# Moving four gate projections and a fold later in the instruction order of a one-core two-layer kernel

**Profile.** The page is one execution under the profiler, slowest core; times in us unless marked ns, Lnnn a source line. Parts: engine busy times, 40 slices in busy tenths (PEclk is TensorE's granted clock), DMA queues, the critical chain, the costliest instruction groups (busy, mean ns, idle before and its releaser), DMA issues.

```text
span 1217.2 us, 20288 instructions
## 1 busy us (share of the span) xinstructions
PE 1074.9 (88%) x8265; PEld 861.5 (71%) x8265; DVE 495.6 (41%) x975; ACT 363.9 (30%) x547; POOL 382.4 (31%) x175
## 2 busy tenths in 40 slices
PE   9999999999999999999999999886667676776776
PEld 7999899999999988797889787453333333333333
DVE  4357934601136886648864423231111111111113
ACT  4554253434447656234342103100000000000001
POOL 4867577888776774141030000000000000000000
PEclk8999899999999998999999899998888888888898
DMA  7645446556655553113121685999999999999994
GB/s 235 195 131 156 123 143 187 165 182 181 184 172 188 174 161 97 56 36 139 70 80 62 251 319 206 388 427 428 428 428 428 428 428 429 427 429 428 428 402 173
DMA packets 41553, 303.96 MB, mean 250 GB/s; under 512 B 4869, under 2 KB 5253, under 8 KB 27786
## 3 DMA queue, kind: packets, MB, share of 16 engines
q1 hardware_dynamic: 41194, 302.43, 65.5%
q10 hardware_dynamic: 288, 0.52, 0.1%
HBM read 301.89 MB, written 1.05 MB: 249 GB/s over the span
## 4 chain that ended last, share of the span: by engine, by line
PE 59%; DMA 24%; DVE 13%; issue 2%; SPq 1%; ACT 0%; DVEq 0%; ACTq 0%
DMA arena<-down 14%; PE bank L436 10%; PE bank L437 10%; PE bank L438 10%; DMA weights<-gate_up 7%; PE bank L807 7%; PE bank L1249 4%; PE bank L1266 4%; DMA arena<-gate_up 3%; DVE arena L2170 1%; PE bank L1220 1%; PE bank L1278 1%; DVE arena L2367 1%; DVE arena L2365 1%; DVE arena L1943 1%
## 5 line engine op out<-in xcount | busy, mean ns | idle before, releaser
L2742 POOL TENSOR_TENSOR rounded<-weights,rounded 128x1024 fp32r<-128x1024 f32 x152 | 368.0, 2449 | 180.6 <-ACT rounded L1343 169.3
L436 PE MATMUL bank<-rounded 128*128 128x256 f32 (+2 forms) x784 | 223.3, 285 | 0.7 <-POOL rounded L2742 0.7
L438 PE MATMUL bank<-rounded 128*128 128x256 f32 (+2 forms) x784 | 221.9, 283 | 0.0
L437 PE MATMUL bank<-rounded 128*128 128x256 f32 (+2 forms) x784 | 221.6, 283 | 0.0
L1343 ACT ACTIVATE rounded<-weights 128x1024 fp32r<-128x1024 f32 x146 | 147.2, 1052 | 86.5 <-PE bank L438 56.4
L436 PEld LDWEIGHTS bank<-rounded 128*128 128x128 f32 (+1 forms) x784 | 147.9, 189 | 2.9 <-POOL rounded L2742 1.2
L437 PEld LDWEIGHTS bank<-rounded 128*128 128x128 f32 (+1 forms) x784 | 147.4, 188 | 0.7 <-issue 0.7
L438 PEld LDWEIGHTS bank<-rounded 128*128 128x128 f32 (+1 forms) x784 | 146.9, 187 | 0.3
L436 PE MATMUL bank<-rounded,rounded 128*128 128x256 f32 (+2 forms) x456 | 133.1, 292 | 1.2 <-DVEq L2172 0.5
L437 PE MATMUL bank<-rounded,rounded 128*128 128x256 f32 (+2 forms) x456 | 131.3, 288 | 0.0
L438 PE MATMUL bank<-rounded,rounded 128*128 128x256 f32 (+2 forms) x456 | 131.3, 288 | 0.0
(11 more groups left out here) (448 smaller groups left out, 1368.8 us busy)
## 6 DMA issues: line engine op xcount, KB each, us to landing
weights<-front SPq DMA_DIRECT2D x152, 512.0 KB, 4.2
arena<-down SPq DMA_DIRECT2D x30, 2048.0 KB, 20.6
weights<-gate_up SPq DMA_DIRECT2D x28, 2048.0 KB, 33.4
arena<-gate_up SPq DMA_DIRECT2D x28, 2048.0 KB, 33.2
weights<-front SPq DMA_DIRECT2D x8, 2048.0 KB, 7.9
arena<-gate_up SPq DMA_DIRECT2D x4, 1536.0 KB, 32.9
weights<-gate_up SPq DMA_DIRECT2D x4, 1024.0 KB, 15.0
arena<-down SPq DMA_DIRECT2D x4, 1024.0 KB, 7.6
```

What stands on the lines that cost most here:

```text
L436: nc.tensor.matmul(out, a[0], b[1], start=start, stop=False)
L437: nc.tensor.matmul(out, a[0], b[0], start=False, stop=False)
L438: return nc.tensor.matmul(out, a[1], b[0], start=False, stop=stop)
L2742: nc.gpsimd.tensor_tensor(lo, raw[q % RAW], hi.bitcast(f32), ALU.subtract).then_inc(sem("w_lo"), 1)
```

**Starting point.**

| what | before |
|---|---|
| time, median of 3 runs | 1219.32 us (1218.07 to 1220.49) |
| profiled execution: its own time, its span | 1219.32 us, 1217.2 us |
| TensorE matmul busy | 1074.9 us (88%) |
| TensorE weight load busy | 861.5 us (71%) |
| VectorE, ScalarE, GpSimd busy | 495.6, 363.9, 382.4 us |
| mean granted TensorE clock | 0.942 of full speed |
| chain that ended last, by engine | PE 59%, DMA 24%, DVE 13%, issue 2% |

**Reference program.**

```python
hn = rms_norm_2(h, norm_g)
proj = hn @ w_in
f_in, qkv, z, ab, gate_f, gate_d = jnp.split(proj, points, axis=-1)
fg = f_in.reshape(bsz, seq_len, 4, 128)
f_mix = jnp.real(jnp.fft.fft2(fg, axes=(1, 3), norm="ortho"))
y_f = f_mix.reshape(bsz, seq_len, F_WIDTH) @ w_fourier
qkv = jax.nn.silu(depthwise_conv_centred(qkv, conv_w))
q, k, v = jnp.split(qkv, [QK_WIDTH, 2 * QK_WIDTH], axis=-1)      # q, k normalised per head
a_f, b_f, a_b, b_b = jnp.split(ab, 4, axis=-1)
g_f = -jnp.exp(a_log_f) * jax.nn.softplus(a_f + dt_bias_f)        # g_b, beta_b likewise
beta_f = jax.nn.sigmoid(b_f)
o = gated_delta(q, k, v, g, beta)  # both ways, chunked; needs cumsum(g) in each chunk
y_d = (rms_norm_2(o, out_norm_g) * jax.nn.silu(z)) @ w_delta
merged = jax.nn.sigmoid(gate_f) * y_f + jax.nn.sigmoid(gate_d) * y_d
out = merged @ w_out               # then the experts
```

**Change tried.**

`gf(0)` and `gf(1)` no longer stand between the projection of k3 and `gsum`: all four `gf` are issued around the units, and the Fourier matmuls come later among the units. ScalarE's sigmoids and VectorE's `fold` and `split_fourier` move accordingly, and the two blocks of `gate_f` weights come behind `v` in the weight order. No operation is added or removed.

```diff
-        FIN, K0, GF, K1, V0, V1, GF2, WF, Q0, Q1, ZB, GD, WD, WO2 = 28, 29, 30, 31, 32, 33, 34, 35, 36, 37, 38, 40, 42, 44
+        FIN, K0, K1, V0, V1, GF, WF, Q0, Q1, ZB, GD, WD, WO2 = 28, 29, 30, 31, 32, 33, 35, 36, 37, 38, 40, 42, 44
...
             turn[WK] += 6
-            def gf(j):
-                project_T([f"gf{j}"], (GF, GF2)[j // 2], hn_x, SEQ, column=j % 2 * 2 * P)
-
-            gf(0)
-            gf(1)
             pe.wait_ge(sem("gl"), 2)
             f = begin("gsum", (3,))
...
+            def gf(j):
+                project_T([f"gf{j}"], GF + j // 2, hn_x, SEQ, column=j % 2 * 2 * P)
+
...
             spread("k", 1, 2, LEN)
-            gf(2)
+            gf(0)
             pe.wait_ge(sem("k_done"), 2)
             meta_keys()
             unit(0)
-            fourier_features()
+            gf(1)
             unit(1)
-            fourier_tokens()
+            gf(2)
             unit(2)
             meta_level(0)
-            gf(3)
+            fourier_features()
             unit(3)
             to_tokens("v", 1, lambda h: v_T[1][:, h, :], 2, ((6,), (7,), (3,)))
             turn[WK] += 3
+            fourier_tokens()
+            gf(3)
             pe.wait_ge(sem("yf_split"), 2)
             wf(0)
...
-            for j in range(2): take_gf(j)
             for p, t in regions:
                 nc.scalar.activation(beta[p, t], beta[p, t], ACT.Sigmoid)
...
-            take_gf(2)
             meta_exps()
             unit_exps(0)
+            unit_exps(1)
+            take_gf(0)
+            unit_exps(2)
+            for j in (1, 2): take_gf(j)
             for i in range(2):
                 f = got(f"fa{i}")
...
-            unit_exps(1)
-            unit_exps(2)
             unit_exps(3)
             tokens("v", 1)
             take_gf(3)
...
-            nc.vector.memset(f_even[:, :, MIDDLE + 1:], 0.0)
-            link(nc.vector.memset(f_odd[:, :, P:MIDDLE + 1], 0.0))
-            for g in range(4): fold(g)
             for h in range(4):
                 conv(f"k{h + 4}", kT[:, h + 4, :], "k", 12 + h, 0)
...
             meta_rows()
+            nc.vector.memset(f_even[:, :, MIDDLE + 1:], 0.0)
+            link(nc.vector.memset(f_odd[:, :, P:MIDDLE + 1], 0.0))
             unit_rows(0)
             meta_a()
+            for g in range(4): fold(g)
             unit_rows(1)
             unit_systems(0)
             unit_rows(2)
             unit_systems(1)
             meta_t(0)
-            split_fourier()
             unit_systems(2)
             unit_rows(3)
             unit_systems(3)
+            split_fourier()
...
-    gate_f = parts(w["gate_f"])
-    front += [in_halves(w["four"]), k[0], gate_f[0], k[1], v[0], v[1], gate_f[1]] + [in_halves(I["w_fourier_2"][0]), q[0], q[1]]
+    front += [in_halves(w["four"]), k[0], k[1], v[0], v[1]] + parts(w["gate_f"]) + [in_halves(I["w_fourier_2"][0]), q[0], q[1]]
```

More of the change, by code:

```diff
@@ L1598, in unit_exps, with take_gf @@
                     act.sem_inc(sem("unit_e"), 1)
+            def take_gf(j):
+                f = got(f"gf{j}")
+                link(nc.scalar.activation(y_four[:, 2 * j:2 * j + 2, :], two(f.bank), ACT.Sigmoid))
+                act.sem_inc(free[f.b], 1)
+                act.sem_inc(sem("gate_f"), 1)
             def query_exps(u):
@@ L2404, in add_out, with fold @@
                 dve.sem_inc(sem("o_b"), 1)
+            def fold(g):
+                x = f_T[:, g, :]
+                mirror = x[:, LEN - 1:MIDDLE:-1]
+                nc.vector.tensor_tensor(f_even[:, g, 1:MIDDLE], x[:, 1:MIDDLE], mirror, ALU.add)
+                nc.vector.tensor_copy(f_even[:, g, 0:MIDDLE + 1:MIDDLE], x[:, 0:MIDDLE + 1:MIDDLE])
+                nc.vector.tensor_tensor(f_odd[:, g, 0:P], x[:, 1:P + 1], mirror[:, 0:P], ALU.subtract)
+                link(nc.vector.tensor_tensor(f_odd[:, g, MIDDLE + 1:EDGE], x[:, P + 1:MIDDLE], mirror[:, P:], ALU.subtract))
+                dve.sem_inc(sem("f_T"), 1)
             def split_fourier():
```

**After the run.** Slower: a run takes 0.91% more time than it did.

| what | before | after |
|---|---|---|
| time, median | 1218.91 us (1218.07 to 1220.49) | 1229.71 us (1228.67 to 1232.68) |
| ratio, after to before | | 1.0091, 95% interval 1.0070 to 1.0112 |
| profiled execution: its own time, its span | 1219.32 us, 1217.2 us | 1229.96 us, 1228.0 us |
| mean granted TensorE clock | 0.942 | 0.938 |
| TensorE matmul busy | 1074.9 us | 1079.5 us |

The change made the kernel 10.8 us slower, by the medians and by the spans of the two profiled executions. The direction was forecast; the size was not (+6 us).

The account below looks back on a forecast made before the run. The prediction took TensorE to set the pace where the change acts. Its terms, +11.4 - 3.3 - 2.0 filled, summed to about +6 us, giving 1225.0 us, range 1220.5 to 1228.5.

Parts of the forecast that it names:

- +6 us: Whole kernel: the forecast net loss, +11.4 - 3.3 - 2.0 filled, about +6 us; slower was given 0.80.
- 11.4 us of matmuls: In front of gsum: gf0 and gf1 are about 11.4 us of TensorE time, which comes back at the units.
- passed to the end: Behind the units: the loss of about 6 us reaches the end, as q, inverses, router and expert weights wait.
- 7.7 us of standstill: In front of gsum: TensorE stands still about 7.7 us, from k3's end near 409.3 to gl's at 417.0 us.
- nothing of the change lies ahead of that chain: VectorE's chain to gl: the change leaves it alone, so gl still ends at 417.0 us.
- 3.3 us, by which VectorE is lighter without the fold: In front of k4's convolution: VectorE runs 3.3 us earlier, so about 3.3 of 3.7 us hold to the units.
- 2.0 us filled: Among the units: gf0 and gf1 fill 2.0 us, from TensorE's waits of 1.1 and 1.5 us behind unit 3.
- The strongest way to a faster kernel: Between the units: dense projections raise the clock and hide unlisted delays, 8 us or more, giving 1217 us; faster 0.10.

**Why the prediction was right in direction and too small.**

**What held.** The forecast was that gf0 and gf1, 11.4 us of matmuls, had filled a wait: TensorE would stand still in front of the sums of `gl`, gain little there, and do the two projections later as extra work. That is the main cause. TensorE stood still for 5.6 us in front of those sums (`gsum`), where it had not waited before; it reached them only 5.7 us earlier, and 11.4 us of matmuls came back later. With gf0 and gf1 put back in front of them, with their sigmoids and weights, and everything else left as the change has it, the kernel took 1218.35 us, 1.0019 of the kernel before, against 1.0091 with the change: 8.8 of the 10.8 us. These 8.8 us hold both the work that lost its cover and the late sigmoid of gf1, told below. The loss passed to the end, as forecast: what is behind the transposes of k took 661.3 us before and 661.6 us after.

**The wait was over-sized, for a reason that was not seen.** The forecast took 7.7 us of standstill from the end of `gl` in the trace before, and held that nothing of the change lies ahead of that chain. In it, one 16x16 operation of VectorE's chain lasted 2.31 us, because it could not go on until GpSimd had finished a subtraction:

```profile
414.18 2.31 DVE L2220 SCALAR_TENSOR_TENSOR arena<-arena 16x16 f32<-16x16 f32 x1
```
```profile
411.70 4.76 POOL L2742 TENSOR_TENSOR rounded<-weights,rounded 128x1024 fp32r<-128x1024 f32 x2 [2.01 <-ACT rounded L1343]
```

(VectorE, then GpSimd, before.) Something did lie ahead: without the projections no new weights are wanted there, GpSimd is idle, and the same operation takes 0.16 us after the change:

```profile
414.52 0.16 DVE L2220 SCALAR_TENSOR_TENSOR arena<-arena 16x16 f32<-16x16 f32 x1
```

With gf0 alone put back GpSimd was busy again and the operation took 2.27 us. So `gl` ended 1.8 us earlier than the forecast took it to. The Trainium skill, "SBUF — State Buffer", section "SBUF: two separate sides", says that VectorE and GpSimd share a pair of ports as an exclusive lock, which a VectorE operation with two SBUF inputs needs too when it meets a GpSimd operation that reads SBUF; the trace agrees, 2.31 us beside a running GpSimd operation and 0.16 us without one.

**What was gained up to the units was under-sized, and did not come by the step that was named.** The forecast had 3.3 us, by which VectorE is lighter without the fold. Measured: `gsum` 5.7 us earlier; 3.5 us of it given back, as the clock fell to half in the standstill and k4 and k5 ran at it; then 1.5 us gained up to the first transposes of v and 1.5 us up to unit 0. In all 5.3 us. The 3.75 us that are reached at the transposes look like the 3.3 us, but that is luck. With gf0 and gf1 back in front of `gsum` and the fold still later, TensorE came to the norms of k0 no sooner than before, and VectorE waited 2.2 us for k4's matmuls: there TensorE set the pace and not VectorE. No run left the fold where it was and moved the projections, so what the fold gave beside them isn't shown. The two gains of 1.5 us are the clock: before, its mean was 0.94 from 434 to 461 us and 0.82 from 469 to 478.5 us; after, it was 1.00 in the same places (432.5 to 458.3 and 465.8 to 473.7 us). No wait of TensorE stood just ahead of the falls, and the order of its work in these places did not change. When the gap in front of `gsum` was filled with matmuls that nobody reads, the clock was 0.94 and 0.82 there again. Why it falls in one kernel and not in another stays open, so these 3.0 us cannot be put down to the change.

**The step that failed: "2.0 us filled" among the units.** The forecast let the two projections fill 2.0 us of the waits that TensorE had behind unit 3, so that they would cost 9.4 us there. The stage from unit 0 to the first `meta_level(1)` grew from 36.60 to 51.88 us, by 15.3 us, which is 3.9 us more than the two projections themselves. The old waits of 1.5 and 1.1 us did go, but new ones came, of 2.7 and 1.1 us, and the clock fell behind them; its mean in the stage was 0.91 against 0.96. The forecast looked at what the projections could hide on TensorE and not at their other end: each also needs a bank, and a sigmoid on ScalarE to empty it. The wait of 2.7 us was for that: ScalarE had exponentials of the units in front of gf1's sigmoid and had to load its tables twice on the way, 1.28 us each by the trace. The Trainium skill, "ScalarE: Activation LUTs", section "What ACT_TABLE_LOAD costs", has the same for the load alone, about 1283 ns. With only that sigmoid moved one place earlier on ScalarE the stage took 48.04 us, that is, 36.60 + 11.4 to within 0.1 us, and the kernel 1225.21 us: by the traces nearly all of the 3.9 us are this sigmoid and the slow clock behind the wait that it caused, 1.0 us the wait and 2.8 us the clock. How much the clock adds is not fixed: in the run with the gap in front of `gsum` filled, the sigmoid was as late and its wait as long, and the stage took 48.09 us at a mean clock of 0.97, without the other new wait.

That other wait, 1.1 us in front of the second half of unit 0's rows, was still there with the sigmoid moved; the old ones that are gone made up for it. It is GpSimd once more. VectorE gives the bank for these rows free behind a 16x128 operation, which lasted 2.13 us after and 0.65 us before. VectorE after, then before, then GpSimd after:

```profile
476.11 2.13 DVE L2255 TENSOR_TENSOR arena<-arena 16x128 f32<-16x128 f32 x1
```
```profile
480.95 0.65 DVE L2268 TENSOR_TENSOR arena<-arena 16x128 f32<-16x128 f32 x1
```
```profile
473.44 7.02 POOL L2742 TENSOR_TENSOR rounded<-weights,rounded 128x1024 fp32r<-128x1024 f32 x3 [9.13 <-ACT rounded L1343]
```

These are three subtractions of 2.34 us each, and the operation ends (478.24 us) with the second of them. In the run with the filled gap it took 0.66 us and the wait was gone.

**The other side of the forecast.** The strongest way to a faster kernel was that projections between the units raise the granted clock. They hardly did: in the stage of the units it was 0.91 against 0.96, and 0.97 with the late sigmoid moved. In front of unit 0 it was 1.00 against 0.82, but one projection stands there in both kernels. The standstill in front of `gsum` lowered it to 0.77 from 415 to 432.5 us.

**The sum.** +11.4 for the two projections, -5.3 up to unit 0 (-5.73 for the earlier `gsum`, +3.51 for the clock behind the standstill, -3.05 for the clock further on), +3.9 among the units, +0.8 for the rest (0.4 ahead of the change, 0.1 and 0.3 behind it): 10.8 us, where +11.4 - 3.3 - 2.0 = +6 was forecast.

**What stays open.** With matmuls that nobody reads put into the gap in front of `gsum`, the clock stayed up there and the norms of k0 came 3.0 us earlier; up to unit 0 that was lost again to the clock, but for 0.3 us of a wait for VectorE, and the kernel came 3.2 us earlier to the transposes of k by what it gained among the units. Whether the slow clock behind the standstill costs anything at the end is not settled by it: the interval of its ratio, 1.0054 to 1.0109, covers most of that of the change.

**What to carry to other kernels.**

A projection that stands in front of a wait is covered for as long as the wait lasts, here for 5.7 of 11.4 us, and costs its full length where nothing waits: before moving it, read from the other engine's timeline when the signal behind it will come, and where the new place has as long a wait. Then follow the moved work on every engine that it touches; here the bank was held by a sigmoid that stood behind other work on ScalarE, and one line moved there was worth 3.8 us by the trace. A wait that is cut or made also moves the clock, so sum up by stages between landmarks, not by the list of waits alone. And a stage can lose or gain 1.5 us by the clock with its own order unchanged, so a gain of that size in one trace is not yet the work of a change.

**What the runs showed of the hardware.**

A 16x16 operation of VectorE of two SBUF operands lasted 0.16 us alone and 1.8 to 2.4 us when it met a running subtraction of GpSimd; each of the six kernels has at least one such. In the profile it looks like a long operation and not like a wait. After a standstill of 5.6 us TensorE's granted clock was 0.50 for the next 6 us of dense matmuls; with 46 extra matmuls in the gap it stayed at 1.00. It also fell with TensorE counted busy all along: before, to 0.66 from 450 to 453 us, behind 2.1 us of matmuls of 4x128 by 4x272; after, the same matmuls at 446.7 us were followed by 1.00. Such a fall cost 1.5 us of its stage.
